# Residual of the second 1024 tokens added in the last slab instead of preloaded into the accumulator; operand reloads spread over seven quads

## The diff under test

- `yacc` is no longer loaded with the second pass's residual. In the first slab of the second pass the first product of each part is copied into `yacc` (`y_add`), once the first pass's store of that place is done.
- In the last slab of the second pass each layer-2 quad adds two 128x1024 float32 pieces of residual from new buffers `xl` (four pairs, in the place of `rh[1..4]`, whose last reader is the last layer-1 quad). Four pairs are loaded when that quad's products are done, the other four one per quad as pairs come free.
- The seven `h2c` loads are issued one per layer-2 quad of the last slab of the first pass.
- Three of quad 1's four weight loads no longer wait for the stored residual and the last sums of the output projection, only for the drained output banks; the fourth waits for the sums, too.
- The gate projections are spread anew over the attention steps: 102 over all 160, and one more in each of the last six (the ones without a q projection), where it was 108 over all.
- The matmuls of a 128-token projection are all issued in its head, not split 6 and 10.

```diff
-        want = (s + 1) * (NG - TAIL) // STEPS
+        want = (s + 1) * (NG - TAIL - QLEAD) // STEPS + max(0, s + 1 - (STEPS - QLEAD))
...
         p.add("quad", q)
+        if ps == 0 and sl == 3 and layer == 2 and i < 7:
+            p.add("h2load", (fq[-1], PRODUCTS[i]))
         if q.prev and q.prev.layer == 2 and q.prev.sl == 3:
             p.add("ystore", q.prev)
+        if ps == 1 and sl == 3 and layer == 2:
+            for n in (range(4) if i == 0 else [i + 3] if i < 5 else []):
+                x = Job()
+                x.i, x.f = n, fq[-1].f
+                p.add("xlload", x)
...
-                if ps == 0 and sl == 3 and layer == 1:
-                    p.add("h2load", fq[-1])
...
+    xl = [at(f"xl{i}", [128, 2, 1024], F32, OWN + 8192 * i) for i in range(4)]
...
-                if j.ps == 0:
-                    w.wait_ge(y_out[j.i], 32)
-                    for c in (j.i, j.i + 8):
-                        e.dma_start(out=yacc[:, c, :], in_=x2s[c, :, 1024:2048]).then_inc(y_in[j.i], 16)
+            elif kind == "xlload":
+                for b, n in fq_last(j.f):
+                    w.wait_ge(filled[b], n)
+                if j.i >= 4:
+                    w.wait_ge(xl_set, 2 * (j.i - 3))
+                for h in range(2):
+                    e.dma_start(out=xl[j.i % 4][:, h, :], in_=x2s[j.i + 8 * h, :, 1024:2048]).then_inc(xl_in[j.i % 4], 16)
             elif kind == "h2load":
                 w.wait_ge(p1_out, 16 * 32)
-                for x in PRODUCTS:
-                    b, n = j.f[x]
-                    w.wait_ge(filled[b], n)
-                    e.dma_start(out=rh[x][:, :, :], in_=h2c[x - 1]).then_inc(h2_in[x - 1], 16)
+                q, x = j
+                w.wait_ge(filled[q.f[x][0]], q.f[x][1])
+                e.dma_start(out=rh[x][:, :, :], in_=h2c[x - 1]).then_inc(h2_in[x - 1], 16)
...
                 if q.k == 0 and x == 1:
-                    x2_stored(w)
                     for b, c in mk.out:
                         w.wait_ge(drained[b], c)
+                    for i in range(3):
+                        ws_load(e, p.quads[1], i)
                     w.wait_ge(sqe_set, 64)
                     w.wait_ge(acc_set, 60)
-                    for i in range(4):
-                        ws_load(e, p.quads[1], i)
+                    ws_load(e, p.quads[1], 3)
...
-                    if j.ps == 1:
-                        w.wait_ge(y_in[j.i], 32)
                     if j.before:
                         quad_added(w, j.before)
+                    if j.ps == 1 and j.sl == 0:
+                        w.wait_ge(y_out[j.i], 32)
+                    if j.ps == 1 and j.sl == 3:
+                        w.wait_ge(xl_in[j.i % 4], 32 * (j.i // 4 + 1))
+                        for h in range(2):
+                            c = j.i + 8 * h
+                            e.tensor_tensor(out=yacc[:, c, :], in0=yacc[:, c, :], in1=xl[j.i % 4][:, h, :],
+                                            op=ALU.add).then_inc(xl_set, 1)
+                        w.wait_ge(xl_set, 2 * j.i + 2)
                     w.wait_ge(filled[be], ne)
-                    e.tensor_tensor(out=y12, in0=psum[be][:, :], in1=y12, op=ALU.add).then_inc(yadd_set, 1)
-                    e.tensor_tensor(out=y22, in0=psum[be][:, :], in1=y22, op=ALU.add).then_inc(drained[be], 1)
+                    y_add(e, w, j, y12, be).then_inc(yadd_set, 1)
+                    y_add(e, w, j, y22, be).then_inc(drained[be], 1)
...
+    def y_add(e, w, q, y, b):
+
+        if q.ps == 1 and q.sl == 0:
+            return e.tensor_copy(out=y, in_=psum[b][:, :])
+        return e.tensor_tensor(out=y, in0=psum[b][:, :], in1=y, op=ALU.add)
...
-                for k in (range(6) if kind == "f_head" else range(6, NCH)):
+                cut = NCH if j.n == 128 else 6
+                for k in (range(cut) if kind == "f_head" else range(cut, NCH)):
...
-                if kind == "f_tail":
-                    ins.then_inc(filled[b], 1)
+                    if k == NCH - 1:
+                        ins.then_inc(filled[b], 1)
```

More of the change, by code:

```diff
@@ L804, in build_program @@
     ws_in = [sems(f"ws_in{i}", 4) for i in range(2)]
-    h2_in, y_out, y_in = sems("h2_in", 7), sems("y_out", 8), sems("y_in", 8)
+    h2_in, y_out, xl_in = sems("h2_in", 7), sems("y_out", 8), sems("xl_in", 4)
+    xl_set = sem("xl_set")
     xp_in, p1_out, y_last = sem("xp_in"), sem("p1_out"), sem("y_last")
@@ L962, in sync_program, with fq_last @@
         w.wait_ge(y_last, 64)
+    def fq_last(f):
+        return [f[x] for x in PRODUCTS]
     def x2_stored(w):
@@ L1461, in vector_program @@
                 w.wait_ge(filled[bd], nd)
-                e.tensor_tensor(out=y21, in0=psum[bd][:, :], in1=y21, op=ALU.add).then_inc(drained[bd], 1)
+                y_add(e, w, j, y21, bd).then_inc(drained[bd], 1)
             elif kind == "quad":
@@ L1480, in vector_program @@
                 if j.layer == 2:
-                    e.tensor_tensor(out=y11, in0=psum[ba][:, :], in1=y11, op=ALU.add).then_inc(drained[ba], 1)
+                    y_add(e, w, j, y11, ba).then_inc(drained[ba], 1)
                 if j.k + 1 < len(p.quads):
```

## The program it belongs to

```python
    proj = rmsnorm(x, norm1_g) @ w_in                   # (2, 8192, 15872)
    o_a = ...   # three dilated attention groups of 8 heads, merged by their denominators
    o_b = ...   # sliding-window grouped-query attention with sinks, 16 heads
    merged = sigmoid(proj[gates a]) * (o_a @ w_branch_a) + sigmoid(proj[gates b]) * (o_b @ w_branch_b)
    x = x + merged @ w_out
    h2 = rmsnorm(x, norm2_g)
    x = x + jnp.square(jax.nn.relu(h2 @ w_ff1)) @ w_ff2  # w_ff1 2048x8192, w_ff2 8192x2048
```

## Where the time went without the edit

| what | before |
|---|---|
| time, median of 3 runs | 4494.45 us |
| the profiled execution's own time | 4493.87 us |
| span of the profiled core (core 2, the slowest) | 4492.3 us |
| spans of the eight cores | 4476.5 to 4492.3 us |
| TensorE matmul busy | 4380.1 us (98%) |
| VectorE / ScalarE / GpSimd busy | 50% / 39% / 10% |
| mean granted TensorE clock | 0.996 |
| feed-forward matmuls start, first to last | 2903.4 to 4487.7 us |
| one 512-column add into `yacc` on VectorE | 0.68 us |

### Its profile

How to read it: one execution, slowest core, us unless ns; L and a number is a source line. 1 busy time by engine, 2 the same in 40 slices (tenths; PEclk the granted TensorE clock), 3 DMA queues, 4 the chain that set the end, 5 groups by cost and what they waited for, 6 DMA issues and landing times.

```text
span 4492.3 us, 69155 instructions; the slowest of 8 cores (4476.5 to 4492.3 us)
## 1 busy us (share of the span) xinstructions
PE 4380.1 (98%) x22386; PEld 2110.4 (47%) x22834; DVE 2256.1 (50%) x3182; ACT 1740.9 (39%) x3064; POOL 450.4 (10%) x848
## 2 busy tenths in 40 slices
PE   6999999999999999999999999999999989999999
PEld 3544445454455555555544444444444434444444
DVE  3446661012566666666624433656665444544545
ACT  4434441024555555555522222152332514243341
POOL 0000000000000000000010000111111111111111
PEclk9999999999999999999999999999999999999999
DMA  8673333442344444444286755878776697666667
GB/s 208 168 134 71 77 83 65 77 101 64 77 108 96 106 95 111 98 102 103 62 217 149 139 134 157 202 110 128 127 124 88 106 217 135 86 88 88 87 88 145
DMA packets 312603, 519.00 MB, mean 116 GB/s; under 512 B 131136, under 2 KB 159808, under 8 KB 304832
## 3 DMA queue, kind: packets, MB, share of 16 engines
q0 software_dynamic: 111552, 270.59, 37.7%
q1 hardware_dynamic: 200704, 243.96, 19.6%
HBM read 617.60 MB, written 125.44 MB: 165 GB/s over the span
## 4 chain that ended last, share of the span: by engine, by line
PE 92%; DMA 4%; issue 1%; ACT 1%; DVE 1%; SPq 0%; DVEq 0%; ACTq 0%; POOL 0%; POOLq 0%
PE bank L1686 32%; PE bank L1570 23%; PE bank L1557 11%; PE bank L1588 10%; PE bank L1638 5%; PE bank L1647 3%; PE bank L1630 2%; PE bank L1602 2%; DMA ws<-w_ff 2%; PE bank L1580 2%; PE bank L1617 2%; DMA xr<-xT 1%; DMA xt<-xe 1%; PE bank L1540 1%; PE bank L1622 0%
## 5 line engine op out<-in xcount | busy, mean ns | idle before, releaser
L1570 PE MATMUL bank<-hO,w 128*128 128x512 bf16 x3694 | 856.4, 379 | 4.4
L1686 PE MATMUL bank<-ru,ws 128*128 128x512 bf16 x3512 | 776.7, 381 | 17.2 <-DVE ws L1515 13.5
L1686 PE MATMUL bank<-rh,ws 128*128 128x512 bf16 x3513 | 775.4, 380 | 17.1 <-DVE ws L1451 11.1
L1686 PEld LDWEIGHTS bank<-ru,ws 128*128 128x128 bf16 x3584 | 351.7, 98 | 441.1 <-issue 22.6
L1686 PEld LDWEIGHTS bank<-rh,ws 128*128 128x128 bf16 x3584 | 350.9, 98 | 440.0 <-issue 20.6
L1570 PEld LDWEIGHTS bank<-hO,w 128*128 128x128 bf16 x3776 | 362.3, 98 | 405.8
L1588 PE MATMUL bank<-hO,w 128*128 128x512 bf16 x2009 | 476.2, 380 | 4.1
L1290 DVE SCALAR_TENSOR_TENSOR kst<-bank,gvec_s,rb 128x512 bf16<-128x512 f32 (+1 forms) x154 | 293.2, 1904 | 262.3 <-ACT rb L1078 262.3
L1026 POOL DMA_DIRECT2D ws<-w_ff x512 | 271.3, 530 | 1318.9 <-PE bank L1686 797.2
L1069 ACT ACTIVATE sq<-bank 128x512 bf16<-128x512 f32 x314 | 184.0, 586 | 394.6 <-PE bank L1570 389.9
L1588 PEld LDWEIGHTS bank<-hO,w 128*128 128x128 bf16 x2048 | 200.7, 98 | 229.3 <-issue 2.2
(11 more groups left out here) (134 smaller groups left out, 4636.4 us busy)
## 6 DMA issues: line engine op xcount, KB each, us to landing
ws<-w_ff POOLq DMA_DIRECT2D x512, 256.0 KB, 4.5
w<-w_in POOLq DMA_DIRECT2D x112, 512.0 KB, 7.2
xt<-xe SPq DMA_DIRECT2D x32, 1024.0 KB, 5.6
gz<-zst POOLq DMA_DIRECT2D x128, 256.0 KB, 2.9
gt<-gz SPq DMA_DIRECT2D x128, 256.0 KB, 5.9
vn_a<-vst SPq DMA_DIRECT2D x138, 128.0 KB, 2.1
w<-woc POOLq DMA_DIRECT2D x32, 512.0 KB, 5.5
xr<-xT SPq DMA_DIRECT2D x64, 256.0 KB, 5.3
```

Of the source, the lines that this page charges most:

```text
L1570: ins = e.matmul(psum[b][:, 0:j.n], lhsT=wt[j.piece.s][:, 128 * k:128 * k + 128], rhs=hB[:, k, :] if last else hsl(k, j.t0, j.n), start=(k ...
L1686: ins = e.matmul(psum[b][:, :], lhsT=ws[q.k % 2][i][:, 128 * k:128 * k + 128], rhs=(rh if q.layer == 1 else ru)[x][:, k, :], start=(k == 0 ...
```

## Expected

The prediction took TensorE to bound the feed-forward part, idle only where weights come late. Its terms, -21 + 12 - 3 - 4 = -16 us, gave 4478 us, between 4463 and 4492 us; faster 0.67, the same 0.27, slower 0.06.

## Measured

Change in run time: +0.56%.

The kernel became slower: the ratio of after to before is 1.0056, 95% interval 1.0037 to 1.0075. The fastest executions took 4509.26 us after and 4487.64 us before. The profiled executions span 4509.5 us on the slowest core after and 4492.3 us before; the mean over the eight cores is 4503.9 and 4484.7 us, 19.2 us more. That mean was 4494.8 to 4512.5 us over fifteen executions of the kernel after, so the profiled one is an ordinary one.

The account below looks back on a forecast made before the run.

Parts of the forecast that it names:

- Where it acts: Feed-forward part: TensorE bounds it and stands still only where weights come late; about 29 us lost around the pass boundary.
- The last slab, 12 us given back: Last slab of the second pass: about 4 us stall for the first residual pair, 8 us for late weights and pairs.
- The way in which it could go wrong: Last slab: late residual pairs hold up VectorE's weight sums in every quad, 29 us given back instead of 12, 4495 us.
- The boundary, 21 us won: Pass boundary: without the 8.4 MB reload of yacc, about 8 of the 29 us lost remain, 21 us won.
- The earlier weight loads for the second quad, 3 us won: Start of the feed-forward: TensorE lacks 4.3 of 20 us; three earlier weight loads win about 3 us.
- The gate projections moved to the end of attention, 4 us: End of attention: TensorE lacks 3.1 of 20 us; the moved gates win about 4 us with the window behind it.

## Looking back

### Why the prediction was wrong

The forecast was 4478 us, 0.4% faster; the kernel became 0.56% slower (0.37 to 0.75%). The main cause is the 8.4 MB of residual that the change loads in the last slab: there the slab of 8 quads takes 129.8 us instead of 96.7 (means of the cores). With these loads taken out and VectorE's adds kept it took 97.2 us and the kernel ran at 0.997 of before; with half of them (4.2 MB) 110.2 us and 1.0004.

**Where it acts (TensorE bound, idle for late weights): right.** In the last slab of the kernel after, the chain of waits is matmuls, one residual pair of 11.1 us and three weight loads of 17.5 to 19.5 us; the median weight load there lands after 15.2 us (mean of the cores) against 6.6 before.

**The last slab, 12 us given back: wrong, this is the step that failed most; it was 33.** The prediction took the slab's mean DMA share of 0.80, added 0.30 for the new loads, and priced 4 us for the first residual pair and 8 us for late weights and late pairs. The first pair was waited for on every core, VectorE's wait being 5.1 to 8.3 us; what was mis-sized is the late weights. The mean hid where the free share lay. Windows of the kernel before, core 2, from the slab's start to its end (length, busy time of TensorE, its weight loads, VectorE, ScalarE, GpSimd, then clock, DMA share, GB/s):

```profile
4391.00:4403.00 12.00, 11.95 (x56) 5.44 (x56) 7.28 (x13) 3.74 (x7) 2.12 (x4) 1.00 0.64 89
4403.00:4455.00 52.00, 51.74 (x238) 23.58 (x241) 27.01 (x42) 7.41 (x13) 9.01 (x17) 1.00 0.94 167
4455.00:4467.00 12.00, 11.95 (x57) 5.44 (x56) 6.39 (x10) 1.71 (x3) 2.12 (x4) 1.00 0.87 181
4467.00:4488.00 21.00, 20.89 (x96) 9.35 (x96) 10.49 (x17) 2.85 (x5) 0.00 (x0) 1.00 0.32 110
```

From the second quad on the engines are 94% busy with weights and stores; what is free is the last 21 us, when no weights are loaded any more (GpSimd issues none). This kernel asks for the last residual pair at the fifth of the eight quads, so nearly all of the residual goes ahead of the last weight load, at its full engine time. No run tried to put the last pairs into the free end, or all of them into an earlier slab (in the 300 us from 4000 us on the engines of core 2 were 61% busy before). An estimate from the rows: 8.4 MB were 29 us of all engines at the pass boundary before (84 us for 24.12 MB), and half of that is 15; measured were +13 us for 4.2 MB and +33 for 8.4. The engine time of a MB is itself no constant: two rows of the last slab with the same 5.24 MB of stores have 36.0% of 60 us (the kernel before) and 26.5% (no residual loads, adds kept), 3.0 to 4.1 us per MB, which makes 25 to 35 us of 8.4 MB.

How it takes the time from the weights can be read, in part, from the packets. In 60 us of the last slab of before the weight queue moved 2863 packets, 47.7 per us, at 57.1% of the engines, and the other queue 1440. After, in 97 us of a full stretch, the weight queue moved 3244, 33.4 per us, and the other 3360, at 46.3 and 48.8%: the weights, which had 57.1% of the engines before, get less than half. That the two counts are nearly equal is no rule: with half of the loads, in the 27 us in which these were under way (core 5), the weight queue moved 646 packets and the other 1044. The two queues in the kernel before, core 2, 4406 to 4466 us (packets, MB, share of the 16 engines):

```profile
q0 software_dynamic: 2863, 5.21, 57.1%
q1 hardware_dynamic: 1440, 5.24, 36.0%
```

By the Trainium skill, page "DMA: Bandwidth & Descriptors", section "Queues, rings and completion order", each DMA engine goes round-robin between the queues that have work, a packet at a time. No run here tests it by itself: the counts are 3360 to 3244 in one stretch and 1044 to 646 in another.

**The way in which it could go wrong, late residual pairs holding up VectorE's weight sums in every quad: near in size, wrong in cause.** It priced 29 us; 33 were measured. VectorE waited for a pair in one of the eight quads, the same on all cores. With the wait and the adds moved behind the weight sums the slab took 130.9 us, no shorter, and with the loads kept but wait and adds dropped it still took 118.3 us. So the first pair's wait of 7.9 us, real in the trace, was no price of its own. Of the further 11.5 us between 118.3 and 129.8 us, 5 are left in the mean span over all executions compared (4497.4 and 4502.6 us), with ranges that overlap; whether the adds cost anything beside the loads stays open.

**The boundary, 21 us won: direction right, size wrong; 6.6 us.** This second miss is 14 us, against 21 us in the last slab; with a last slab at 12 us the kernel would have come out some 2 us faster, not 16. Two errors. The loss of 29 us was read on one core; the mean of the eight before is 22.3 us. And 8 us were to remain; 15.7 did. The prediction counted spreading the seven operand loads as a help. With them issued in one go the boundary lost 9.5 us (four cores, where the change lost 15.9 and the kernel before 22.0) and, in a second pair of kernels without residual loads, 10.3 instead of 13.8 us: 9 late weight loads over the eight cores instead of 16. Why is argued, not shown: in a burst the operand loads go before most of the stores, and one per quad they meet the stores all along the slab.

**The earlier weight loads for the second quad, 3 us won: as forecast, 3 to 6 us** (loss in the first 60 us of the feed-forward part 7.6 us before and 2.6 after, 2.0 to 4.8 in six other kernels with the same edit); the hole at 2920 us, at a clock of 0.91, closed to 20.00 us busy of 20. This edit was not tried alone.

**The gate projections moved to the end of attention, 4 us: right in sign, smaller.** The feed-forward part began 2.7 us earlier (1.2 to 3.6 in six other kernels with the same edits), and that is all that they and the head of the 128-token projections can have won together. On the slowest core of each, the hole in the 20 us from 2240 us stayed (16.91 to 16.68 us busy), and the 20 us behind it filled (17.99 to 20.00). They were not tried apart.

The sum by the traces is -2.7 - 5.1 - 6.6 + 33.1 = +18.7 us, against 19.2 us between the cores' mean spans.

### What to carry to other kernels

Moving a transfer to another stretch is free only if the destination has free DMA time before the point at which its data, and the critical loads behind it, are needed: cut the stretch into pieces, since a mean of 0.80 can be 0.94 where it matters and 0.32 where nothing is waited for. If there is none, price the moved bytes at their full engine time, as a first estimate: here 29 us, where 33 were measured. When a bulk queue and a critical queue are both full, expect the critical one to fall behind: here from 47.7 to 33.4 packets per us. One burst can then be cheaper than the same bytes spread beside other traffic, as it was here by 3.5 to 6.5 us.

### What the runs showed of the hardware

With both queues filling the engines to 95%, weight loads of 256 KB landed after 17.0 us where they landed after 5.2 to 6.2 us with the stores alone (15.2 against 6.6 us as means of the cores, with and without the change), and their queue fell from 47.7 to 33.4 packets per us. The split of packets between the queues was 3244 to 3360 in 97 us, with the loads but no adds 3209 to 3114, and 646 to 1044 in 27 us with half of the loads: near one to one over a slab, not in each stretch of it. Under this the cores drift apart: the last slab took 96.7 to 97.1 us on the eight cores before, 125.0 to 133.0 after, and 104.4 to 134.6 with the loads alone. VectorE's adds of 128x1024 float32 took 1.22 us each, and two per quad of 12 us cost TensorE next to nothing.
